# Reordering the prologue of an eight-core decoder-layer kernel: later states and constants, earlier key halves, row copies on ScalarE, zero products in TensorE's waits

**Trace summary.** One profiled execution on the slowest core, in us unless ns is written; L12 is line 12 of the kernel. 1 busy time (PEld: TensorE's weight loads), 2 busy tenths in 40 slices (PEclk: granted clock), 3 DMA queues, 4 the chain that ended last, 5 costly groups with the idle time before them and its releaser, 6 DMA issues.

```text
span 850.0 us, 11392 instructions; the slowest of 8 cores (843.9 to 850.0 us)
## 1 busy us (share of the span) xinstructions
PE 720.0 (85%) x4472; PEld 435.3 (51%) x4472; DVE 283.6 (33%) x723; ACT 222.9 (26%) x570; POOL 40.2 (5%) x113
## 2 busy tenths in 40 slices
PE   5998999999999999999988899975666676575676
PEld 4786987879788787969444433311111111111112
DVE  6873574645557464655141300000000000000002
ACT  6543443635344363443221110000000000000001
POOL 1030010101001010100000000000000000000000
PEclk9998999999999999999999799999999999999998
DMA  9999855563645546365699999999999999999994
GB/s 274 347 301 344 248 172 204 152 259 109 204 160 171 201 153 258 106 228 191 214 327 341 328 333 344 346 347 330 339 347 345 327 337 350 343 337 337 344 348 166
DMA packets 34522, 231.85 MB, mean 273 GB/s; under 512 B 4653, under 2 KB 5045, under 8 KB 7333
## 3 DMA queue, kind: packets, MB, share of 16 engines
q1 hardware_dynamic: 33013, 227.43, 77.7%
q0 software_dynamic: 1312, 3.65, 2.9%
q10 hardware_dynamic: 144, 0.04, 0.0%
HBM read 228.62 MB, written 2.49 MB: 272 GB/s over the span
## 4 chain that ended last, share of the span: by engine, by line
PE 49%; DMA 41%; ACT 5%; DVE 3%; issue 2%; SPq 0%; ACTq 0%; DVEq 0%
PE psum L841 30%; DMA raw<-in_w_gate_up 24%; DMA raw<-in_w_down 8%; PE psum L845 7%; PE psum L847 6%; PE psum L846 6%; DMA raw<-in_w_in 4%; DMA raw_states<-in_w_down 4%; ACT sg L619 2%; ACT whi L441 1%; DMA x_t<-in_x_t 1%; DVE dec L1187 0%; DVE kn L1187 0%; PE psum L965 0%; PE psum L1069 0%
## 5 line engine op out<-in xcount | busy, mean ns | idle before, releaser
L841 PE MATMUL psum<-raw,u 128*36 128x512 f32 x656 | 155.1, 606 | 63.1 <-DMA raw<-in_w_gate_up 59.0
L845 PE MATMUL psum<-u_hl,whi 128*128 128x276 f32 x512 | 162.1, 317 | 1.4 <-DVE wlo L447 1.4
L847 PE MATMUL psum<-u_hl,wlo 128*128 128x276 f32 x512 | 149.1, 291 | 0.0
L846 PE MATMUL psum<-u_hl,whi 128*128 128x276 f32 x512 | 148.9, 291 | 0.0
L841 PEld LDWEIGHTS psum<-raw,u 128*36 128x36 f32 x656 | 35.3, 114 | 179.7 <-DMA raw<-in_w_gate_up 107.9
L845 PEld LDWEIGHTS psum<-u_hl,whi 128*128 128x128 f32 x512 | 97.8, 191 | 11.0 <-issue 8.4
L846 PEld LDWEIGHTS psum<-u_hl,whi 128*128 128x128 f32 x512 | 97.8, 191 | 0.0
L847 PEld LDWEIGHTS psum<-u_hl,wlo 128*128 128x128 f32 x512 | 97.4, 190 | 0.0
L841 PE MATMUL psum<-raw,fh 128*36 128x512 f32 x304 | 73.2, 608 | 24.2 <-DMA raw<-in_w_down 24.2
L1187 DVE TENSOR_SCALAR gu_rows<-psum,r_ffn 36x512 f32<-36x512 f32 x11 | 8.3, 756 | 241.5 <-PE psum L841 241.5
L447 DVE TENSOR_TENSOR wlo<-raw,whi 128x1024 fp32r<-128x1024 f32 x64 | 80.2, 1259 | 7.6 <-ACT whi L441 7.5
(11 more groups left out here) (252 smaller groups left out, 752.3 us busy)
## 6 DMA issues: line engine op xcount, KB each, us to landing
raw<-in_w_gate_up SPq DMA_DIRECT2D x82, 1024.0 KB, 32.9
raw<-in_w_in SPq DMA_DIRECT2D x64, 1024.0 KB, 7.2
raw<-in_w_down SPq DMA_DIRECT2D x37, 1024.0 KB, 32.8
raw<-in_w_out SPq DMA_DIRECT2D x16, 1024.0 KB, 6.6
raw_states<-in_w_down SPq DMA_DIRECT2D x6, 1024.0 KB, 32.7
raw_states<-in_w_gate_up SPq DMA_DIRECT2D x6, 1024.0 KB, 33.6
x_t<-in_x_t SPq DMA_DIRECT2D x4, 552.0 KB, 8.5
bcast<-gate_rows POOLq DMA_DIRECT2D x7, 202.5 KB, 6.3
```

What stands on the lines that cost most here:

```text
L841: return pe.matmul(out, a, b, start=start, stop=stop, skip_group_check=True)
L845: pe.matmul(out, w_high, u_hl[:, k, 0, :], start=start, stop=False)
L846: pe.matmul(out, w_high, u_hl[:, k, 1, :], start=False, stop=False)
L847: return pe.matmul(out, w_low, u_hl[:, k, 0, :], start=False, stop=stop)
```

**Old kernel.**

| | before |
|---|---|
| time, median of 3 runs | 851.51 us (850.98 to 851.73) |
| span of the profiled execution, slowest core (5) | 850.0 us |
| spans of all cores | 843.9 to 850.0 us |
| PE busy | 720.0 us (85%) |
| DVE, ACT, POOL busy | 283.6, 222.9, 40.2 us |
| bytes moved, mean rate | 231.85 MB, 273 GB/s |
| chain that ended last | PE 49%, DMA 41%, ACT 5%, DVE 3% |
| high part of half a unit, ACT (L441) | 1049 ns |
| low part of half a unit, DVE (L447) | 1259 ns |

**Task.**

```python
def decoder_layer(x, st, ..., lead, chunk):
    u = rmsnorm(x, norm_pre_mix)
    mo, new_st = mixer(u, st, w_in, ...)       # proj = u @ w_in; mLSTM and gated DeltaNet; mix @ w_out
    x = x + rmsnorm(mo, norm_post_mix)
    u = rmsnorm(x, norm_pre_ffn)
    g, up = split(u @ w_gate_up)
    f = (silu(g) * up) @ w_down
    return x + rmsnorm(f, norm_post_ffn), new_st

# in mixer, the gates that the prologue computes for all heads:
li = mi + b_i;  lf = log_sigmoid(mf + b_f)                      # mLSTM
lg = -exp(A_log) * softplus(ga + dt_bias);  beta = sigmoid(gb)  # DeltaNet
```

**Patch.**

- The states (1.03 MB) are loaded before unit 16 and no longer before unit 11; the table of constants (0.56 MB) behind unit 1 and no longer behind unit 0.
- The splits of head 0's key unit come after two of ScalarE's four squarings, and after the first of VectorE's four pairs of additions. TensorE multiplies four of the eight parts of that unit ahead of the mean square.
- Three small row copies go from VectorE to ScalarE, the four small products of `colg` from VectorE to GpSimd, the copy of `m_out` further back, and the first half of a value split ahead of the scan of the running maximum.
- GpSimd first clears `mix`; TensorE multiplies zeros from it in five 512-column products before the gate products and one among them. Three more products without use stand around the mean square before the feed-forward part.

```diff
--- before.py
+++ after.py
@@ -379,10 +379,10 @@
         rows_out, rows_in = sem("rows_out"), [sem(f"rows_in{i}") for i in range(2)]
         stored, states_out, y_stored, ffn_pads = sem("stored"), sem("states_out"), sem("y_stored"), sem("ffn_pads")
 
-        a_pool = Steps(sem("a_pool"), "wgz eps zst zcs pads zcol")
-        a_act = Steps(sem("a_act"), "uh0 wgh uh1 uh2 uh3 sq0 sq1 sq2 sq3 ln r ea abs exp ln1 bexp eg end iexp em wl kh hb")
+        a_pool = Steps(sem("a_pool"), "warm wgz eps zst zcs pads zcol cg")
+        a_act = Steps(sem("a_act"), "uh0 wgh uh1 uh2 uh3 sq0 sq1 sq2 sq3 ln r ea abs exp ln1 bexp eg end gown egi bc iexp em wl kh hb")
         a_dve = Steps(sem("a_dve"), "clear uo0 xn0 wgl uo1 xn1 uo2 xn2 uo3 xn3 ad0 ae0 ad1 ae1 ad2 ae2 ad3 ae3 gates gb selr z0 z1 li0 li1 an lf lb sp lfv lgv bsc gsc c t8 mx ng msc rown it wlp wls ngg kh0 kh1 kh2 kh3"
-                      + " gb gown egi nb bc mo cols cg0 cg1 cg2 cg3")
+                      + " gbr nb mo cols")
         a_pe = Steps(sem("a_pe"), "gates ss hb cols")
 
         ev = Steps(sem("ev"), "t tqq tqs tqz tqm")
@@ -491,7 +491,7 @@
                 if q == 0:
                     sp.dma_start(wg_raw[:, :, :], A["w_gates"]).then_inc(gates_in, 16)
             for u in range(UNITS):
-                if u == 11:
+                if u == 16:
                     sp.dma_start(states[:, :, :], A["states"]).then_inc(states_in, 16)
                 if u == MIX_AT:
 
@@ -510,9 +510,8 @@
                     src = A["w_gate_up"][8 * g + i] if kind == "gu" else A["w_down"][4 * g + i]
                 for n, (a, b) in enumerate(parts_of(u)):
                     sp.dma_start(raw[RAW_AT[u]][:, a:b], src[:, a:b]).then_inc(arrival(u, n)[0], 16)
-                if u == 0:
+                if u == 1:
                     sp.dma_start(cst[:, :], A["table"]).then_inc(const_in, 16)
-                if u == 1:
                     for dst, name in ((convw, "convw"), (conv_in, "conv_in"), (row_c, "scan"),
                                       (valid, "valid"), (bias8, "bias8"), (bias_q, "bias_q"), (mp, "m_in")):
                         src = A[name]
@@ -531,6 +530,7 @@
 
         @block.gpsimd
         def _(pool):
+            pool.memset(mix[:, :, :], 0.0).then_inc(*a_pool.step("warm"))
             pool.memset(wg_hi[:, :, :].bitcast(F32), 0.0)
             pool.memset(wg_lo[:, :, :].bitcast(F32), 0.0).then_inc(*a_pool.step("wgz"))
             pool.memset(eps_c[:, 0:1], EPS)
@@ -577,11 +577,14 @@
                 pool.dma_start(O["p_states"][:, h, :], p_states[:, h, :]).then_inc(states_out, 16)
 
             cached_rows(0)
-            need(pool, (a_dve, 0, "egi"), (a_act, 0, "end"), (a_act, 0, "iexp"))
+            need(pool, (a_dve, 0, "gbr"), (a_act, 0, "iexp"))
             pool.dma_start(rows_d, rows_b[:, :]).then_inc(rows_out, 16)
             pool.wait_ge(rows_out, 16)
             broadcast_rows(1)
             need(pool, (a_dve, 0, "cols"))
+            for n in range(4):
+                ins = pool.tensor_scalar(colg[0:OWN, n, :], cols[0:OWN, 2, 5 if n < 2 else 1, :], C("group", OWN)[:, n % 2:n % 2 + 1], None, ALU.mult)
+            ins.then_inc(*a_pool.step("cg"))
             pool.memset(kn[:, T + OWN:TP], 0.0)
             for buf in (nat, tinv, uinv):
                 pool.memset(buf[:, T:TP], 0.0)
@@ -636,8 +639,9 @@
                     ins.then_inc(*a_act.step("wgh"))
             for q in range(4):
                 a(f"sq{q}", four(x_t, q), four(x_t, q), ACT.Square, (a_dve, 0, f"xn{q}"), dep=False)
-            for half in range(2):
-                split_hi(act, GK, half)
+                if q == 1:
+                    for half in range(2):
+                        split_hi(act, GK, half)
 
             need(act, (a_pool, 0, "eps"))
             a("ln", r_all[:, :], psum[:, 3, 0:TU], ACT.Ln, (a_pe, 0, "ss"), scale=1.0 / KT, bias=eps)
@@ -695,6 +699,10 @@
             a("bexp", beta[:, 0, :], yf[:, 2, :], ACT.Exp, (a_dve, 0, "lb"))
             a("eg", beta[:, 1, :], g_row[:, :], ACT.Exp, (a_dve, 0, "gsc"))
             a("end", rows_b[:, B_E:B_E + 1], g_row[:, 2 * P - 1:2 * P], ACT.Exp)
+            a("gown", rows_b[:, B_G:B_EG], g_row[:, OWN0:T], ACT.Copy, dep=False)
+            a("egi", rows_b[:, B_EG:B_E], beta[:, 1, OWN0:T], ACT.Copy)
+            need(act, (a_pool, 0, "zcol"))
+            a("bc", src_of(4)[:, 0:T], beta[:, 0, :], ACT.Copy, dep=False)
             for half in range(2):
                 split_hi(act, GV, half)
             own_rows(0)
@@ -749,7 +757,7 @@
                 g("z1", gates_zo[:, :, :], zo[:, h % 2, :, :], ACT.Exp, (ev, h, "tqz"), scale=-1.0, dep=False)
                 g("z2", gates_zo[:, :, :], gates_zo[:, :, :], ACT.Ln, bias=one)
                 g("z3", gates_zo[:, :, :], gates_zo[:, :, :], ACT.Exp, scale=-1.0)
-                need(act, (g_pe, h, "trk"), (a_dve, 0, "cg3"))
+                need(act, (g_pe, h, "trk"), (a_pool, 0, "cg"))
                 for t in range(2):
                     g(f"kh{t}", kh_tok[:, t, :], b5[:, t * P:t * P + P], ACT.Copy, dep=False, scale=cols[:, t, 5, h:h + 1])
                 go(PARTS_BEFORE["q2"])
@@ -881,13 +889,24 @@
                 if at == 7:
                     ins.then_inc(unit_done, 1)
 
+            def keep_busy(bank, a, b):
+
+                mm(psum[:, bank, :], a, b)
+
+            zeros = mix[:, :, :].rearrange("p k t -> p (k t)")
+            need(pe, (a_pool, 0, "warm"))
+            for _ in range(5):
+                keep_busy(5, zeros[:, 0:P], zeros[:, 0:512])
             need(pe, (a_dve, 0, "wgl"))
             for k in range(KT):
                 if k % 4 == 0:
+                    if k == 4:
+                        keep_busy(5, zeros[:, 0:P], zeros[:, 0:512])
                     need(pe, (a_dve, 0, f"xn{k // 4}"))
                 ins = all_tokens(psum[0:GATE_ROWS, 7, 0:TU], wg_hi[:, k, :], wg_lo[:, k, :], k, k == 0, k == KT - 1)
             ins.then_inc(*a_pe.step("gates"))
-            for part in range(DONE[T0]):
+            SQUARES_AT = DONE[T0] + 4
+            for part in range(SQUARES_AT):
                 unit_part(0, part)
             pe.wait_ge(const_in, 16)
             for q in range(4):
@@ -918,7 +937,7 @@
 
             def token_columns():
 
-                need(pe, (a_dve, 0, "bc"), (a_act, 0, "kh"))
+                need(pe, (a_dve, 0, "nb"), (a_act, 0, "kh"))
                 for t in range(3):
                     for n, types in ((0, 4), (1, GATE_COLS - 4)):
                         rows, c0 = QUAD * (types - 1) + H, (t * GATE_COLS + 4 * n) * H
@@ -928,10 +947,10 @@
 
             def first_rows():
 
-                need(pe, (a_dve, 0, "egi"), (a_act, 0, "end"), (a_act, 0, "iexp"))
+                need(pe, (a_dve, 0, "gbr"), (a_act, 0, "iexp"))
                 mm(psum[:, 5, 0:B_W], ones[0:1, :], rows_b[0:1, :]).then_inc(*a_pe.step("hb"))
 
-            for part in range(DONE[T0], DONE[MV]):
+            for part in range(SQUARES_AT, DONE[MV]):
                 if part == TQ_AT:
                     transpose_own(0)
                 if part == ROWS_AT:
@@ -1132,7 +1151,10 @@
             to_channels(1, 4, o_pe, o_act, o_dve)
             for n in (2, 3):
                 to_channels(n, 4, o_pe, o_act, o_dve)
+            keep_busy(7, mean, cst[:, 0:512])
             mean_square(6, o_pe, o_dve)
+            for _ in range(2):
+                keep_busy(7, mean, cst[:, 0:512])
 
 
             pe.wait_ge(ffn_pads, 1)
@@ -1212,8 +1234,9 @@
                 need(dve, (a_act, 0, f"sq{q}"))
                 a(f"ad{q}", tt, x_t[:, 4 * q:4 * q + 2, :], x_t[:, 4 * q:4 * q + 2, :], x_t[:, 4 * q + 2:4 * q + 4, :], ALU.add, dep=False)
                 a(f"ae{q}", tt, x_t[:, 4 * q, :], x_t[:, 4 * q, :], x_t[:, 4 * q + 1, :], ALU.add)
-            for half in range(2):
-                split_lo(dve, GK, half)
+                if q == 0:
+                    for half in range(2):
+                        split_lo(dve, GK, half)
             dve.wait_ge(small_in, 16 * SMALL)
 
             need(dve, (a_pe, 0, "ss"), (a_act, 0, "r"))
@@ -1258,6 +1281,7 @@
             need(dve, (a_pool, 0, "zcol"))
             a("c", tt, src_of(0)[:, 0:T], li[:, :], b_row[:, :], ALU.subtract)
             take(0, GK)
+            split_lo(dve, GV, 0)
 
             s0 = slice(T - DEC, T - DEC + 1)
             a("t8", tt, m8[:, :], yf[:, 0, s0], mp[:, :], ALU.add)
@@ -1267,8 +1291,7 @@
             r_at = lambda n: rows_b[:, B_R + n:B_R + n + 1]
             a("rown", tt, rows_b[:, B_R:B_IN], b_row[:, OWN0:T], m_row[:, OWN0:T], ALU.subtract)
             a("it", ts, rows_b[:, B_IN:B_W], rows_b[:, B_R + OWN_P:B_R + OWN], mp[:, 0:1], None, ALU.add)
-            for half in range(2):
-                split_lo(dve, GV, half)
+            split_lo(dve, GV, 1)
             a("wlp", ts, src_of(1)[:, 0:T - DEC], src_of(0)[:, 0:T - DEC], r_at(OWN_P - 1), None, ALU.add)
```

(12 more changed lines are left out.)

**Predicted.** The prediction took the kernel's end as bound by weight transfers, its start set by TensorE's pace, and the slowest core as deciding. It summed 1.0 + 0.7 + 0.4 = 2.1 us off 851.5 us to 849.4 us, range 846.3 to 852.6 us.

**After the run.** The kernel needs nearly the same time, 0.42% more.

| | before | after |
|---|---|---|
| time, median of 4 runs each | 851.34 us (850.98 to 851.73) | 854.56 us (853.69 to 856.47) |
| ratio after / before | | 1.0042, 95% interval 1.0028 to 1.0056 |
| spans of the cores in the profiled execution | 843.9 to 850.0 us | 847.8 to 853.3 us |
| PE busy, slowest core | 720.0 us | 750.4 us |

The account below looks back on a forecast made before the run.

Parts of the forecast that it names:

- A faster kernel, 2.1 us off, 849.4 us: Whole kernel: 2.1 us off 851.5 us, so 849.4 us; chances faster 0.48, same 0.33, slower 0.19.
- Time won or lost early reaches the end almost undiminished: Final stretch, bound by weight transfers: TensorE's pace through earlier rounds sets its start, so early time should carry through.
- Core 5 gains about 5 us in the first round by later states: First round, core 5: states five units later remove ScalarE's idle time and some 2.9 us of half clock, about 5 us.
- the unit behind the states: First round: a weight unit queued behind the 1.03 MB of states, to come about 3.1 us earlier with later states.
- the stall: First round, core 5 before: ScalarE idles 7.22 us for a weight unit, TensorE stands 2.31 us and its clock falls.
- Only 1.0 us of it counts, for core 1 is next, and the others save 0.7 us: First round: the slowest core sets the time, core 5 is 1.0 us behind core 1; other cores save some 0.7 us.
- The prologue gives a net 0.4 us: Prologue: faster gate products and an earlier key unit against a later mean square, taken as a net gain of 0.4 us.
- full-clock gate products: Prologue, TensorE: filling matmuls may save up to 1.8 us of slow gate products.
- earlier key unit: Prologue: constants loaded behind unit 1 bring that unit 1.7 us earlier, near 19.3 us.
- the late mean square: Prologue: key subtractions ahead of three pairs of additions put the mean square near 26.7 us instead of 24.3.
- the second split: Prologue, after the gate rows: begins near 35.8 us instead of 33.91 us, and TensorE, ahead by then, waits for it.
- The strongest way to the other side: over 2 us of waiting, the clock falls on every core, about 853.5 us: Before the second unit: late mean square idles TensorE over 2 us, fallen clock costs 2.9 us; slower overall had chance 0.19.

**Why the prediction was wrong.**

The main cause: the change splits head 0's key unit ahead of most of the squares' additions, so the mean square comes 3.5 us later (27.25 instead of 23.77 us, means of eight cores). The gate rows hang on it. Before, ScalarE waited 1.0 to 2.7 us for the transfer of the first value unit, which takes up part of the delay; the rest puts the split of that unit at 36.17 instead of 34.39 us. TensorE stands 3.0 us ahead of that unit on every core, and its clock falls behind the wait. The first round starts at 63.33 instead of 59.20 us. Of these 4.13 us, 1.78 us are the later split, and 2.35 us the clock: the stretch from the split to the first round was 24.8 us on all cores before and 26.2 to 29.1 us after. With the products of zeros left out, the same wait of 3.0 us was there on all cores, two of them kept full clock behind it, and on these two the stretch was 24.8 us again. With the key halves put back the ratio to the kernel before fell from 1.0042 to 1.0017. With two zero products in the remaining wait as well, where the clock was 1.00 on all cores, it was 0.9991 (0.9980 to 1.0002). The key halves moved alone into the kernel before gave 1.0066.

**A faster kernel, 2.1 us off, 849.4 us (wrong).** 3.2 us were added, and 854.56 us lies outside the range that was given, which ended at 852.6 us.

**Time won or lost early reaches the end almost undiminished (right).** The first round starts 4.13 us later in the mean, the rounds take 0.59 us less and the stretch behind them 0.08 us more.

**Core 5 gains about 5 us in the first round by later states (right in size, but not all of it is theirs).** Its stretch from the first round to the output stage fell from 409.47 to 404.62 us, by 4.85 us. With later states alone all eight cores had 403.7 to 404.0 us. But the kernel with the key halves moved alone, and its states where they were, had 403.7 to 403.9 us too: once the first round starts late, the unit behind the states is there in time. In the whole change, where core 5 starts that round 6.4 us later, the stall would have gone either way.

**Only 1.0 us of it counts, for core 1 is next, and the others save 0.7 us (right for later states, missed for the whole change).** The seven other cores kept full clock and lost under 1 us there, as forecast: the stretch was 404.56 us in their mean before and 403.8 us with later states alone. But in the whole change it was 404.58 us again. Another part of the change takes the 0.8 us back: one of VectorE's first products of the first round takes 1.13 us instead of 0.34 us on every core, beside a GpSimd operation that the four small products moved to GpSimd (1.16 us) have pushed back. The prediction put this move at nothing, without a reason. It was not run by itself, so that this move is to blame is read from the traces and not shown. The 1.0 us comes from one execution: in 44 further executions of the kernel before, on two other chips, each of the eight cores was the slowest at least once. Later states alone gave 0.9990, with an interval from 0.9978 to 1.0001, so 0.9 us or so and perhaps nothing.

**The prologue gives a net 0.4 us (wrong; this is the step that failed).** The prediction took full-clock gate products and an earlier key unit as a gain, the late mean square as a cost, and set the balance at 0.4 us gained; the runs showed 4.13 us lost up to the first round. The dates in it were good. The key unit was put at 19.3 us and came at 19.23 us on core 5, the mean square at 26.7 us and came at 26.92 us (before it was 24.64 us there, and not 24.3), the second split at 35.8 us and came at 36.02 us. With them in hand the argument stopped, set TensorE's earlier start against them, and guessed the balance. But in the kernel before, on all eight cores, the first round starts 24.8 us after the first value split begins, whatever TensorE did earlier, and ScalarE had been idle before that split until its transfer landed (1.00 us on core 5). So there was nothing to win by anything that left that transfer where it was: the warm gate products and the earlier key unit only bring TensorE sooner to the same wait. What was left of the sum was the loss, 35.8 less 33.9 us, or 1.9 us, and a wait of over 2 us, in which the clock can fall.

**The strongest way to the other side: over 2 us of waiting, the clock falls on every core, about 853.5 us (right).** The wait was 3.0 us and the granted clock of 37 to 46 us under 1.00 on all eight cores. The price was put at 2.9 us and was 1.4 to 1.5 us on five cores, 3.1 us on one and 4.2 to 4.3 us on two, 2.35 us in the mean. The prediction's own terms, 1.7 us saved behind the prologue, 1.9 us of later split and 2.9 us of clock, add up to 854.6 us; that this is the measured 854.56 us is luck, as the saving was smaller and the clock cheaper. The Trainium skill, page "TensorE: Matmul & The Clock Gate", section "HAM oscillation — how this bites in real kernels", describes the same thing, matmuls that start cold, at half clock, behind a wait for data. The trace agrees: behind the wait the matmuls start 0.23 us apart and not 0.13 us.

**A suspicion that fell.** TensorE's busy time rose by 30 us, and its mean clock fell from 0.99 to 0.95. Most of that lies in the feed-forward part, of which these are two windows on core 0 of the changed kernel (TensorE busy first, and granted clock, DMA share and GB/s last):

```profile
500.00:520.00 20.00, 20.00 (x87) 6.11 (x83) 1.36 (x3) 1.71 (x4) 0.00 (x0) 0.81 1.00 349
540.00:560.00 20.00, 20.00 (x88) 6.28 (x86) 1.36 (x3) 1.71 (x4) 0.00 (x0) 0.81 1.00 343
```

TensorE is busy all the time there, but the DMA share is 1.00, and from 500 to 600 us this core moved 342 GB/s, against 339 GB/s before at full clock: the transfers set the pace. From the output stage to the end the cores took 382.52 us after and 382.44 us before, means of eight. So this clock cost nothing that can be measured. Nor did the products of zeros cause it: the kernel with them and with the key halves put back had 1.00 in this stretch (0.98 on one core), and two cores of the kernel with the key halves moved alone, which has none of them, had 0.83. The mean clock of a core fell to 0.95 in executions of the kernel before, too: on two cores of one die in 9 of 22 executions on a second chip, whose median was 858.97 us against 858.65 us for the 13 others.

**What stays open.** With the row copies on ScalarE, its way from the mean square to the value split is longer: 8.9 us with them on seven cores and 9.1 on one, 8.2 us with the key halves moved alone. These 0.7 us matter only while the mean square is late; the copies were not run by themselves, and neither was the value split that was put ahead of the scan, nor the move of the `colg` products to GpSimd. Two zero products in the wait with the key halves left early were not run either (six were too long), so what full clock alone would give back is not shown by a time. Why the clock of the feed-forward part was 0.81 on all cores of the profiled execution of the changed kernel, and near 1.00 on most cores of the others, stays open.

**What to carry to other kernels.**

Before you price a reordering, find which arrival starts the next stage and how far behind it that stage begins on every core; if that distance is the same everywhere (24.8 us here), only the arrival counts, and whatever brings an engine to it earlier buys waiting time, which can cost TensorE its clock. Ask of each operation that is moved forward what now stands behind it in the same engine's order, and follow that to the next place where another engine waits. When your own dates show a wait ahead of TensorE, look up how often the clock fell behind such waits in your traces: here it did behind 25 of 28 waits of 2.5 us and more, so it was the likeliest case and not the exception. And when you move work to an engine that seems idle, look at what stands behind it there and at what will then run beside it: 1.16 us of small products on GpSimd go with 0.8 us lost on VectorE.

**What the runs showed of the hardware.**

- The clock fell behind waits that look alike, and not behind all of them. Over the six kernels that left the wait for the first value unit unfilled, it stayed at 1.00 in 37 to 46 us behind all 15 waits up to 1.7 us, fell behind three of five between 1.8 and 2.2 us (to 0.62 behind 1.82 us, and not at all behind 2.19 us) and fell behind 25 of 28 of 2.5 us and more. Behind waits of 2.99 to 3.01 us in the kernel without zero products it fell to 0.81 on five cores and 0.68 on one, and stayed at 1.00 on two. The time until it rose again differed as well: with the same wait of 3.0 us the changed kernel lost from 1.4 to 4.3 us by it.
- Products of zeros in the wait went with a clock that stayed up: with six of them it was 1.00 on all eight cores, where waits of the same length without them lowered it on 14 of 16; with two, and a shorter wait, it was 1.00 on all eight too. A float32 product of 128 x 128 with 512 columns took 0.8 to 0.9 us there (4.85 us for six, 1.98 us for two), with 128 columns of weights, while the kernel's own with 39 columns of weights take 0.45 us (5.35 us for 12).
- A VectorE product and a GpSimd operation that ran at the same time did not overlap freely. One of VectorE's 128 x 128 products took 1.13 us beside a 0.66 us `TENSOR_TENSOR` of GpSimd, and 0.34 us when that operation was over before it, the same on every core.
- The granted clock stood at 0.81 for 100 us in the feed-forward part on all eight cores, in every 20 us of it, between the two levels of 2.4 and 1.2 GHz. The Trainium skill, page "TensorE: Matmul & The Clock Gate", section "Seeing it yourself", has a state of 13/16 (0.81) that holds for a whole die while three or more of its cores run dense matmuls; the windows agree with that figure. They do not agree with the whole die: in the kernel with the key halves moved alone, cores 0 and 1 had 0.83 in that stretch and cores 2 and 3 of the same die 1.00. No run here was made to test what sets it off.
